# The tile loop of a band attention, put in another order: projections of the next tile inside the present one

## What was changed

`front` is cut in two: `front_a` (square, sum, reciprocal root) keeps its place between the halves, and its sixteen multiplies on VectorE (`front_h`) are issued one with each head of the second half. The key and query projection of tile t + 1 (`kq`) is issued after the heads of tile t and before the output projection of tile t. The value projection and the output projection take their PSUM from the five buffers `pj` in turn, where they took it from the two of `pp`. The load of tile t + 2 is issued after the store of tile t.

```diff
--- before.py
+++ after.py
@@ -853,9 +853,9 @@
             if i - skew >= 0:
                 stages[i - skew][1]()
 
-    cnt = {"nb": 0}
-
-    def front(t):
+    cnt = {"nb": 0, "nj": 0}
+
+    def front_a(t):
         x = xs[t % 2]
         k.act(sq[:], x[:], AF.Square, (x.b,), (sq.b,))
         p0 = pp[cnt["nb"] % NB]
@@ -865,25 +865,20 @@
                  (cst["ones"].b, sq.b), (p0.b,))
         k.act(rstd[:], p0[:, 0:TT], AF.Ln, (p0.b,), (rstd.b,), bias=EPS, scale=1.0 / D)
         k.act(rstd[:], rstd[:], AF.Exp, (rstd.b,), (rstd.b,), scale=-0.5)
-        for c in range(KC):
-            k.stt("dve", hkv[:, c, :], x[:, c, :], gkv[:, c:c + 1], rstd[:], ALU.mult, ALU.mult,
-                  (x.b, gkv.b, rstd.b), (hkv.b,))
-        for c in range(KC):
-            k.stt("dve", hq[:, c, :], x[:, c, :], gb[:, c:c + 1], rstd[:], ALU.mult, ALU.mult,
-                  (x.b, gb.b, rstd.b), (hq.b,))
-
-    load(0)
-    front(0)
-    for t in range(NT):
+
+    def front_h(t, i):
         x = xs[t % 2]
-        if t + 1 < NT:
-            load(t + 1)
-        nb = cnt["nb"]
+        c = i % KC
+        dst, gsrc = (hkv, gkv) if i < KC else (hq, gb)
+        k.stt("dve", dst[:, c, :], x[:, c, :], gsrc[:, c:c + 1], rstd[:], ALU.mult, ALU.mult,
+              (x.b, gsrc.b, rstd.b), (dst.b,))
+
+    def kq(t):
         kTt = kTr[t % 4]
         stages = []
         for which in range(2):
             for kc in range(KC):
-                def mk(which=which, kc=kc, i=nb):
+                def mk(which=which, kc=kc, i=cnt["nj"]):
                     wsrc, hsrc, gsrc, dst = (wkv, hkv, kng, kTt) if which == 0 else (wq, hq, qng, qT)
                     p, sqb, rkb = pj[i % NBJ], sqk[i % NBJ], rk[i % NBJ]
 
@@ -903,20 +898,25 @@
                     return first, second
 
                 stages.append(mk())
-                nb += 1
+                cnt["nj"] += 1
         pipeline(stages, 3)
+
+    def vproj(t):
         for sub in range(NSUB):
             vb = vr[(t * NSUB + sub) % 8]
             for half in range(2):
-                p = pp[nb % NB]
-                nb += 1
+                p = pj[cnt["nj"] % NBJ]
+                cnt["nj"] += 1
                 col = D + half * 512
                 for c in range(KC):
-                    k.mm(p[:], hkv[:, c, sub * 128:(sub + 1) * 128], wkv[:, c, col:col + 512], c == 0, c == KC - 1,
+                    k.mm(p[:, 0:512], hkv[:, c, sub * 128:(sub + 1) * 128], wkv[:, c, col:col + 512], c == 0, c == KC - 1,
                          (wkv.tok(col), hkv.b), (p.b,))
-                k.copy("act", vb[:, half * 8:(half + 1) * 8, 0:64], p[:].rearrange("p (a b) -> p a b", a=8),
+                k.copy("act", vb[:, half * 8:(half + 1) * 8, 0:64], p[:, 0:512].rearrange("p (a b) -> p a b", a=8),
                        (p.b,), (vb.b,))
+
+    def att(t):
         stages = []
+        nb = cnt["nb"]
         for sub in range(NSUB):
             for h in range(AH):
                 def mk(sub=sub, h=h, i=len(stages), g=nb + (sub * AH + h) // 4):
@@ -926,7 +926,8 @@
                     onb = on[qb % 2]
                     kc, e = h // 2, h % 2
                     prt = slice(e * 64, (e + 1) * 64)
-                    ps, psb, tb, pt = pSc[i % NS], pScb[i % NS], tmp[i % NS], PT[i % NS]
+                    ii = i - (1 if (sub == 1 and t + 1 < NT) else 0)
+                    ps, psb, tb, pt = pSc[ii % NS], pScb[ii % NS], tmp[ii % NS], PT[ii % NS]
                     po = pO[g % NB]
                     cs_ = slice(j0 * 128, 640)
 
@@ -940,6 +941,8 @@
                         k.stt("dve", tb[:, cs_], ps[:, cs_], 0.125, bias[:, h, cs_], ALU.mult, ALU.add,
                               (psb, bias.b), (tb.b,))
                         k.act(pt[:, cs_], tb[:, cs_], AF.Exp, (tb.b,), (pt.b,))
+                        if sub == 1 and t + 1 < NT:
+                            front_h(t + 1, h)
 
                     def second():
                         hl = h % 4
@@ -968,20 +971,36 @@
 
                 stages.append(mk())
             if sub == 0 and t + 1 < NT:
-                stages.append((lambda: front(t + 1), lambda: None))
-        nb += (NSUB * AH) // 4
-        cnt["nb"] = nb
+                stages.append((lambda: front_a(t + 1), lambda: None))
+        cnt["nb"] = nb + (NSUB * AH) // 4
         pipeline(stages, 2)
-        nb = cnt["nb"]
+
+    def wo_res(t):
+        x = xs[t % 2]
         for oc in range(KC):
-            p = pp[nb % NB]
-            nb += 1
+            p = pj[cnt["nj"] % NBJ]
+            cnt["nj"] += 1
             for c in range(KC):
                 k.mm(p[:, 0:TT], wo[:, c, oc * 128:(oc + 1) * 128], oT[:, c, :], c == 0, c == KC - 1,
                      (wo.tok(oc * 128), oT.b), (p.b,))
             k.tt("dve", x[:, oc, :], x[:, oc, :], p[:, 0:TT], ALU.add, (x.b, p.b), (x.b,))
-        cnt["nb"] = nb
         k.dma(xout_v[:, :, t * TT:(t + 1) * TT], x[:], sch[t % 2], (x.b,), (xout.b(t),))
+
+    load(0)
+    if NT > 1:
+        load(1)
+    front_a(0)
+    for i in range(2 * KC):
+        front_h(0, i)
+    kq(0)
+    for t in range(NT):
+        vproj(t)
+        att(t)
+        if t + 1 < NT:
+            kq(t + 1)
+        wo_res(t)
+        if t + 2 < NT:
+            load(t + 2)
 
 
 def _lay(vec, c):
```

## The program it belongs to

```python
# x: (8, 4096, 1024) f32; 16 heads of 64; CHUNK 64, 8 past chunks
def shared_kv(h, kv_norm_g, w_kv, k_norm_g):
    u = rmsnorm(h, kv_norm_g)
    k, v = jnp.split(u @ w_kv, 2, axis=-1)
    k = rmsnorm(k.reshape(b, s, ATT_HEADS, ATT_HEAD_DIM), k_norm_g)
    ...
def chunk_band_attention(h, w_q, q_norm_g, rel_bias, w_o, k_pad, v_pad):
    q = rmsnorm((h @ w_q).reshape(...), q_norm_g) * (ATT_HEAD_DIM ** -0.5)
    ...
    def one_chunk(args):            # each chunk: own chunk and the 8 before
        sc = einsum('bthd,bshd->bhts', qi, kb) + bias
        p = softmax(where(valid, sc, -inf))
        return einsum('bhts,bshd->bthd', p, vb)
    ...
    return o @ w_o
# layer 1: x = x + chunk_band_attention(rmsnorm(x, b_norm_g), ...); x = x + swiglu_ffn(...)
```

## The kernel as it stood

| what | value |
|---|---|
| time, median of 2 (range) | 5728.22 us (5727.62 to 5728.82) |
| profiled execution, own time | 5726.91 us |
| profiled execution, span of the slowest core | 5725.3 us |
| spans of the 8 cores | 5692.5 to 5725.3 us |
| TensorE matmul (PE), busy | 4433.9 us (77%) |
| VectorE (DVE), busy | 1881.2 us (33%) |
| ScalarE (ACT), busy | 1714.8 us (30%) |
| mean granted TensorE clock, slowest core | 0.856 |

### Profiler output for the unedited kernel

How to read it: one execution, slowest core, us unless ns; L and a number is a source line. 1 busy time by engine, 2 the same in 40 slices (tenths; PEclk the granted TensorE clock), 3 DMA queues, 4 the chain that set the end, 5 groups by cost and what they waited for, 6 DMA issues and landing times. The chain is left out here.

```text
span 5725.3 us, 93108 instructions; the slowest of 8 cores (5692.5 to 5725.3 us)
## 1 busy us (share of the span) xinstructions
PE 4433.9 (77%) x34880; PEld 3306.6 (58%) x34880; DVE 1881.2 (33%) x3841; ACT 1714.8 (30%) x3458; POOL 303.5 (5%) x436
## 2 busy tenths in 40 slices
PE   2888888887467999999936777777767478888888
PEld 1444444444356887888824454554545367777777
DVE  1434443443012222222214454444454222222222
ACT  0443343334000222122214545454545112222222
POOL 1112211221000000000000000000000000000000
PEclk8999999989778999999967767676767689999999
DMA  6111111110984000010050000000000530000000
GB/s 121 39 49 34 41 47 37 45 41 30 180 197 144 31 31 31 31 45 31 23 119 30 16 30 16 20 26 16 31 16 23 94 70 31 30 28 29 31 30 31
DMA packets 263397, 278.14 MB, mean 49 GB/s; under 512 B 7472, under 2 KB 238640, under 8 KB 262448
## 3 DMA queue, kind: packets, MB, share of 16 engines
q1 hardware_dynamic: 217344, 212.42, 12.0%
q0 software_dynamic: 45616, 59.77, 6.8%
HBM read 231.28 MB, written 100.66 MB: 58 GB/s over the span
## 5 line engine op out<-in xcount | busy, mean ns | idle before, releaser
L286 PE MATMUL p_r_pq<-s_r_win,s_r_h 128*128 128x512 bf16 x2048 | 482.9, 397 | 14.2 <-ACT s_r_sg L299 14.2
L299 ACT ACT_TABLE_LOAD x130 | 166.8, 1283 | 1074.9 <-DMA s_fa_x<-xT 418.3
L311 DVE SCALAR_TENSOR_TENSOR s_a_tmp<-p_a_pSc,s_a_bias 128x640 f32<-128x640 f32 (+4 forms) x512 | 385.3, 778 | 223.7 <-PE p_a_pSc L286 204.5
L299 ACT ACTIVATE s_a_PT<-s_a_tmp 128x640 bf16<-128x640 f32 (+4 forms) x512 | 357.3, 703 | 282.9 <-DVE s_a_rec L314 151.8
L286 PE MATMUL p_fb_ps_u<-s_fb_h,s_fb_wgu 128*128 128x256 bf16 x2816 | 377.9, 279 | 34.7 <-DMA s_fb_wgu<-b_w_gu 34.7
L286 PE MATMUL p_fb_ps_g<-s_fb_h,s_fb_wgu 128*128 128x256 bf16 x2816 | 386.9, 283 | 17.8 <-DMA s_fb_wgu<-b_w_gu 11.9
L286 PE MATMUL p_fa_ps_g<-s_fa_h,s_fa_wgu 128*128 128x256 bf16 x2816 | 365.8, 273 | 5.8 <-DVE s_fa_h L311 5.8
L286 PE MATMUL p_fa_ps_o<-s_fa_a,s_fa_wd 128*128 128x256 bf16 x2816 | 335.6, 284 | 39.7 <-DVE s_fa_x L302 39.7
L286 PE MATMUL p_o_ps_o<-s_o_y,s_o_w 128*128 128x256 bf16 x2048 | 248.5, 288 | 151.8 <-DMA s_o_y<-yT 143.6
L286 PEld LDWEIGHTS p_r_pq<-s_r_win,s_r_h 128*128 128x128 bf16 x2048 | 205.1, 102 | 278.7 <-issue 69.6
L286 PE MATMUL p_fb_ps_o<-s_fb_a,s_fb_wd 128*128 128x256 bf16 x2816 | 325.6, 279 | 52.2 <-DVE s_fb_x L302 37.4
(11 more groups left out here) (126 smaller groups left out, 5743.1 us busy)
## 6 DMA issues: line engine op xcount, KB each, us to landing
s_r_xtm<-x SPq DMA_DIRECT2D x16, 1024.0 KB, 7.5
xT<-s_r_xT SPq DMA_DIRECT2D x16, 1024.0 KB, 5.5
yT<-s_r_yT SPq DMA_DIRECT2D x16, 1024.0 KB, 5.1
s_o_x<-xT SPq DMA_DIRECT2D x16, 1024.0 KB, 9.6
s_o_y<-yT SPq DMA_DIRECT2D x16, 1024.0 KB, 14.6
xT<-s_o_x SPq DMA_DIRECT2D x16, 1024.0 KB, 6.2
s_fa_x<-xT SPq DMA_DIRECT2D x16, 1024.0 KB, 5.5
xT<-s_fa_x SPq DMA_DIRECT2D x16, 1024.0 KB, 4.4
```

The costliest lines, as they stand in the source:

```text
L286: self.s.op("pe", lambda e: e.matmul(out, lhsT, rhs, start=start, stop=stop), reads, writes)
L299: self.s.op("act", lambda e: e.activation(out, in_, func, **kw), reads, writes)
L311: self.s.op(eng, lambda e: e.scalar_tensor_tensor(out, in0, scalar, in1, op0, op1), reads, writes)
```

## Timing with the edit

Run time went down by 1.9%.

| | before | after |
|---|---|---|
| ratio of the times, after to before | | 0.9806 (95%: 0.9765 to 0.9846) |
| that ratio on 5728.22 us | | 5617 us |
| shortest executions | 5721.37, 5726.29 us | 5599.95, 5601.63, 5607.82 us |
| profiled execution, time (span of the slowest core) | 5726.91 (5725.3) us | 5652.44 (5650.7) us |
| TensorE matmul, VectorE, ScalarE busy in it | 4433.9, 1881.2, 1714.8 us | 4481.7, 1871.7, 1718.2 us |

The ratio says 1.9% faster, with an interval of 1.5 to 2.4%, so on which side of 2% the gain lies stays open. In some executions of either kernel one or both halves of the chip ran at a lower granted TensorE clock and took longer (with them the median of the kernel after is 5776.37 us); the ratio leaves them out, and in the profiled execution a little of it shows on core 7 (5650.7 us, clock 0.852) and none on core 0 (5564.1 us, 0.866).

What follows compares the result with a forecast made beforehand. Attention only: the wait ending last at each TensorE seam counts, with VectorE pacing the second half. Wins of 2.9, 1.25 and 2.0 us made 6.2 a tile, 93 us over 15 seams, 5635 us; predicted 5638, 5595 to 5690 in 8 of 10.

Steps and rivals of the forecast that it cites:

- The multiplies dealt over the heads: Middle of each attention tile: hole start to last value matmul falls from 27.3 to 24.4 us, winning 2.9 us, not 7.8.
- The pace: Second half of the heads: VectorE sets it at 1.45 us a head, 23.2 us for sixteen.
- the last head: End of the second half: about 1.2 us more until its matmuls are done.
- The wait for the transposed output: Ahead of the output projection: 1.25 us a tile, said to go because other matmul work now stands between.
- the strongest way to the other side: Projection directly after the sparse head loop: clock may rise late; at 7 us a tile the gain goes, 5740 us.
- The wait behind the key and query projection: Ahead of the value projection: 2.0 us a tile waiting for the last k and q normalisation, said to go.
- The new wait: First scores wait for the last copies, as value projections also use the score buffers: some tenths of a us a tile.
- The stalls inside the key and query projection: Within that projection: said to stay, since its skew and its five buffers stay; no size given.
- the wait for the sum of squares: In the attention tile: said to stay; no size given.

## Looking back

### Why the prediction came out right, and where its terms were off

The forecast was 5638 us, from a gain of 6.2 us in each of 15 attention tiles (93 us, or 5635 us by the sum), and most likely within 2%. Measured is a ratio of 0.9806 (0.9765 to 0.9846), 5617 us on 5728 us, so the gain lies at the edge of 2% and the interval decides for neither side. The attention phase became 121 us shorter. The mechanisms were right; three sizes were off, two low and one high, and inside the first of them two errors nearly cancelled.

**Main cause.** The gain comes from two holes in TensorE's work in each attention tile. The one in the middle, where TensorE waited behind sixteen multiplies on VectorE, shrank from 7.8 to 1.9 us, while the heads behind it became 2.4 us slower. The one ahead of the value projection, where TensorE waited for one of two PSUM buffers, 2.1 us a tile and a lower clock after it, closed. With the sixteen normalisation multiplies put back as one block, a tile took 92.15 us instead of 88.37; with the value and output projections put back on two PSUM buffers, 91.1 to 91.7; with only the order of the projections put back, 89.1 to 89.4. That is 3.8, 3.2 and 0.9 us of the 8.2 us that a tile became shorter (96.57 to 88.37). The parts add up to 7.9; the other 0.3 us were not followed up, nor was any pair of them put back together.

**The multiplies dealt over the heads were said to win 2.9 us, not the whole 7.8 us hole.** They won 3.8 by the tile, 3.5 of it in that stretch. That VectorE then paces the second half was right. The pace was 1.28 us a head, though, not 1.45, because the forecast added mean durations (0.820 + 0.477 + ...). VectorE's timeline in the kernel after shows that this counts time twice:

```profile
3678.52 0.82 DVE L311 SCALAR_TENSOR_TENSOR s_a_tmp<-p_a_pSc,s_a_bias 128x640 f32<-128x640 f32 x1 [2.02 <-PE p_a_pSc L286]
...
3686.64 0.47 DVE L311 SCALAR_TENSOR_TENSOR s_a_hkv<-s_a_x,s_a_gkv,s_a_rstd 128x256 bf16<-128x256 f32 x1
3687.03 0.81 DVE L311 SCALAR_TENSOR_TENSOR s_a_tmp<-p_a_pSc,s_a_bias 128x640 f32<-128x640 f32 x1
3687.76 0.47 DVE L311 SCALAR_TENSOR_TENSOR s_a_hq<-s_a_x,s_a_gb,s_a_rstd 128x256 bf16<-128x256 f32 x1
3688.16 0.81 DVE L311 SCALAR_TENSOR_TENSOR s_a_tmp<-p_a_pSc,s_a_bias 128x640 f32<-128x640 f32 x1
3688.89 0.47 DVE L311 SCALAR_TENSOR_TENSOR s_a_hq<-s_a_x,s_a_gb,s_a_rstd 128x256 bf16<-128x256 f32 x1
3689.28 0.17 DVE L314 RECIPROCAL s_a_rec<-p_a_pp 128x4 f32<-128x4 f32 x1
3689.56 0.42 DVE L302 TENSOR_TENSOR s_a_on<-p_a_pp,s_a_rec 128x256 bf16<-128x256 f32 x1
3689.90 0.81 DVE L311 SCALAR_TENSOR_TENSOR s_a_tmp<-p_a_pSc,s_a_bias 128x640 f32<-128x640 f32 x1
```

The engine is full, and the next instruction starts 0.73 us after one listed at 0.81, and 0.39 to 0.40 us after one listed at 0.47. By starts a head costs 0.73 + 0.40, and one in four 0.62 us more (3689.28 to 3689.90), 1.28 us in the mean. The Trainium skill, in "Perfetto Trace Analysis", section "Optimizing Scalar/DVE Operations", says of these engines that a profiled duration holds a write-acknowledgement part that overlaps the next instruction; the trace agrees, with 0.07 to 0.08 us for each. For sixteen heads that is 20.5 us where the forecast had 23.2. But the stretch around them cost 3.0 us and not the 1.2 that the forecast added for the last head: VectorE stood idle for 2.02 us while TensorE did the transposes and the next scores, and from its last eviction to the end of the matmuls went 2.3 us. So 24.4 us were forecast and 23.5 measured, by 2.7 us too much and 1.8 too little; that it came this close is in part luck. The block in the kernel before likewise cost 16 x 0.395 = 6.3 us by starts and not the 7.6 us that the forecast reckoned with; the rest of its 7.82 us hole was the scores' eviction and the scaling of the output behind it.

**The wait for the transposed output was said to win 1.25 us.** With the order alone put back 0.7 to 1.0 us were lost, although the wait came back at its full 1.25 us. For one thing, in the kernel after the wait isn't quite gone: in two of the ten tiles TensorE still waits 1.25 us for that copy, now ahead of the key and query projection. For another, TensorE comes out of the heads at its lower clock (0.50) either way, and whichever projection is first pays for it. In the ten tiles the key and query projection took 24.9 to 26.0 us as the first and 23.4 to 23.8 us as the second, the output projection 7.5 to 7.8 us as the second and 8.5 to 10.0 us as the first. So the strongest way to the other side that the forecast named, the clock rising late at 7 us a tile, didn't come: it cost the key and query projection 1.8 us in the mean and gave the output projection 1.6.

**The wait behind the key and query projection was said to win 2.0 us.** With two buffers alone put back 2.7 to 3.4 us were lost, 3.2 in the mean of the cores. The forecast was short here because it priced the seam by its idle time alone. The clock also fell with the idle time, and the matmuls after it ran at half rate for a while. Filling the hole of the kernel before with useless matmuls, the wait itself kept, made a tile 1.3 us shorter, and 2.0 + 1.3 = 3.3 us is close to the loss that was measured. The seam after shows no idle time and a clock of 1.00 throughout, with the value projection at 7.1 us (6.85 us for the 31 of its 32 matmuls that this trace holds) where it had been 7.1 to 10.0 by tile.

**The new wait**, the first scores on the last copies of v, was put at some tenths of a us a tile, and is 3.3 us in ten tiles. The stalls inside the key and query projection stayed, as forecast (about 6 us a tile in both kernels), and so did the wait for the sum of squares (35.7 us in ten tiles before, 35.5 after).

So the sum by terms was 6.2 and is 8.2 us: +0.9 for dealing the multiplies out, +1.3 for the clock behind the hole, -0.4 for the order, and 0.2 us, after rounding, without an owner.

### What to carry to other kernels

Find the instruction that waits longest on the engine that sets the pace, and look at what stands ahead of its releaser in the releasing engine's queue: sixteen short multiplies issued in one place left TensorE a hole of 7.8 us, and issuing the same sixteen one with each head made the tile 3.8 us shorter. Price a full VectorE by the distance between starts, not by the sum of listed durations, and price a hole in TensorE's work by its idle time plus the slow matmuls that can follow it. Letting each consumer rotate through all PSUM buffers that are free at that point can be worth more than a new order of the work: 3.2 us against 0.9 us a tile here.

### What the runs showed of the hardware

- More work, less time: 16 to 30 useless matmuls in holes of 2.0 to 3.6 us, in six of ten tiles, shortened the mean tile of the kernel before from 96.57 to 95.23 us. The granted clock stayed at 1.00 over the value projections behind these holes, where its mean had been 0.70 to 0.83.
- What the kernel before showed behind its holes: after idle times of 2.0, 2.8 and 3.6 us value projections of 32 matmuls took 8.70 to 8.75, 8.5 to 9.95 and 9.5 to 9.8 us; after 1.2 us 7.07 us. Two that were held up for 1.7 to 1.8 us in their midst kept the clock at 1.00, and so did the key and query projection, with a stall of 0.94 us in every 3.1 us. The length of the idle time alone doesn't decide: with the two buffers put back, one output projection behind 3.45 us of idle time ran at 1.00 and took 7.15 us, and the next one, behind 3.44 us, had 0.70 in the mean and took 10.02 us. The Trainium skill, in "TensorE: Matmul & The Clock Gate", Part 1, says that the throttled state is the default and activity releases it; the trace agrees: with the hole filled the clock stayed at 1.00, and behind the empty one it was 0.50.
- At the full clock the 32 value matmuls of 512 columns start (7.07 - 0.38) / 31 = 0.216 us apart, where 0.38 us is the listed duration of the last one. The Trainium skill, in "TensorE: Matmul & The Clock Gate", section "Wait — 56ns, not 53.3ns?", gives 215.7 ns for it, and the trace agrees.
